# A transformer's last block on one core: the gate's norm applied behind its products, a projection moved into expert passes, gate weights asked for earlier, the store in pieces

**Trace summary.** One profiled execution on the slowest core, in us unless ns is written; L12 is line 12 of the kernel. 1 busy time (PEld: TensorE's weight loads), 2 busy tenths in 40 slices (PEclk: granted clock), 3 DMA queues, 4 the chain that ended last, 5 costly groups with the idle time before them and its releaser, 6 DMA issues.

```text
span 2001.5 us, 30639 instructions
## 1 busy us (share of the span) xinstructions
PE 1856.7 (93%) x12066; PEld 1276.7 (64%) x12066; DVE 718.9 (36%) x1553; ACT 592.4 (30%) x1061; POOL 53.1 (3%) x71
## 2 busy tenths in 40 slices
PE   6989999999999998998999999999999999999967
PEld 4845899989899998967445444444444444444436
DVE  2663477556277644275211111101101101111124
ACT  3455355444255534365111111111111111111123
POOL 0000011000001101001000000000000000000000
PEclk8999999999999998989999999999999999999989
DMA  9637545455465553304999999999999999999960
GB/s 395 266 114 311 225 175 179 158 214 192 143 239 181 190 180 131 106 1 170 381 422 422 422 422 422 422 422 422 422 422 422 422 422 422 422 422 422 422 274 21
DMA packets 83938, 592.63 MB, mean 296 GB/s; under 512 B 9136, under 2 KB 11696, under 8 KB 12304
## 3 DMA queue, kind: packets, MB, share of 16 engines
q1 hardware_dynamic: 83424, 589.77, 73.5%
q10 hardware_dynamic: 432, 1.71, 0.2%
HBM read 590.39 MB, written 1.05 MB: 295 GB/s over the span
## 4 chain that ended last, share of the span: by engine, by line
PE 50%; DMA 29%; DVE 11%; ACT 6%; issue 3%; SPq 1%; ACTq 0%; DVEq 0%
DMA ring<-in_experts 28%; PE ps L2141 16%; DVE wd_lo L1042 6%; ACT wd_hi L644 4%; PE ps L1646 3%; PE ps L1660 2%; PE ps L2129 2%; PE ps L1656 2%; PE ps L1912 2%; PE ps L1913 2%; PE ps L1657 2%; PE ps L1918 2%; PE ps L1674 2%; PE ps L1707 1%; PE ps L1675 1%
## 5 line engine op out<-in xcount | busy, mean ns | idle before, releaser
L2141 PE MATMUL ps<-ring,A 128*64 128x512 f32 x3168 | 700.5, 595 | 52.3 <-ACT A L968 32.0
L2141 PEld LDWEIGHTS ps<-ring,A 128*64 128x64 f32 x3168 | 247.8, 137 | 481.0 <-issue 480.3
L1565 DVE TENSOR_TENSOR A<-ps,W 128x512 f32<-128x512 f32 x66 | 45.3, 687 | 791.5 <-PE ps L2169 791.5
L1042 DVE TENSOR_TENSOR wd_lo<-ring,wd_hi 128x2048 fp32r<-128x2048 f32 x103 | 235.6, 2290 | 195.4 <-ACT wd_hi L644 195.4
L1656 PE MATMUL ps<-aL_hi,wd_hi 128*128 128x256 f32 x1008 | 249.6, 285 | 2.7 <-ACT wd_hi L644 2.0
L1657 PE MATMUL ps<-aL_lo,wd_hi 128*128 128x256 f32 x1008 | 247.0, 283 | 0.0
L644 ACT ACTIVATE wd_hi<-ring 128x2048 fp32r<-128x2048 f32 x103 | 196.0, 1905 | 114.5 <-PE ps L1918 72.4
L1656 PEld LDWEIGHTS ps<-aL_hi,wd_hi 128*128 128x128 f32 x1008 | 193.2, 192 | 5.1 <-issue 3.8
L1657 PEld LDWEIGHTS ps<-aL_lo,wd_hi 128*128 128x128 f32 x1008 | 193.4, 192 | 0.2
L960 ACT ACTIVATE A<-ps 128x512 f32<-128x512 f32 x66 | 39.4, 598 | 477.8 <-PE ps L2141 477.8
L1660 PE MATMUL ps<-aL_hi,wd_lo 128*128 128x256 f32 x1008 | 144.8, 286 | 1.6 <-DVE wd_lo L1042 1.0
(11 more groups left out here) (312 smaller groups left out, 2014.6 us busy)
## 6 DMA issues: line engine op xcount, KB each, us to landing
ring<-in_experts SPq DMA_DIRECT2D x396, 1024.0 KB, 19.9
ring<-in_weights SPq DMA_DIRECT2D x162, 1024.0 KB, 5.0
hT<-in_x SPq DMA_DIRECT2D x1, 1024.0 KB, 7.5
hT<-in_ctx SPq DMA_DIRECT2D x1, 1024.0 KB, 18.1
out<-aT SPq DMA_DIRECT2D x1, 1024.0 KB, 3.9
tab<-in_tables ACTq DMA_DIRECT2D x1, 768.0 KB, 6.7
A<-in_tables SPq DMA_DIRECT2D x1, 548.0 KB, 6.0
tab<-in_tables ACTq DMA_DIRECT2D x1, 528.0 KB, 6.1
```

The costliest lines, as they stand in the source:

```text
L1042: dve.tensor_tensor(wd_lo[:, b], cell(PLAN[name]["first"][k]["cell"]), wd_hi[:, b].bitcast(F32), ALU.subtract).then_inc(split_lo, 1)
L2141: mm = pe.matmul(ps[h * CAP:(h + 1) * CAP, bank, :], x[:, k + c, :], w[:, c, h], start=(first and c == 0), stop=(last and c == 3))
```

**Old kernel.**

| what | value |
|---|---|
| times of the runs | 2011.41, 2012.80, 2005.14 us |
| the profiled execution: its own time, its span | 2003.34 us, 2001.5 us |
| TensorE busy / clock granted, mean | 93% / 0.982 |
| VectorE, ScalarE, GpSimd busy | 36%, 30%, 3% |
| adds of squares on GpSimd, 128x256, mean of one | 736 ns |
| DMA to the ring from the experts, in the chain that ended last | 28% of the span |
| the transfer of p (256 KB) issued at | 914.41 us |
| the first expert transfer issued at | 930.61 us |
| the last expert combination on TensorE | 1931.65 to about 1933.7 us |

**Task.**

```python
def rmsnorm(x, g):
    xf = x.astype(jnp.float32)
    y = xf * lax.rsqrt(jnp.mean(xf * xf, axis=-1, keepdims=True) + EPS)
    return (y * g.astype(jnp.float32)).astype(x.dtype)

# ...
        h = h + mix @ w_out[i]
        h = h + moe(rmsnorm(h, ln2[i]), w_router[i], b_router[i], w_up[i], b_up[i], w_down[i], b_down[i])
        h = h + (p[i] @ w_ple[i]) * jax.nn.sigmoid(rmsnorm(h, ln_ple[i]) @ w_ple_gate[i])
    return rmsnorm(h, ln_f)
```

**Change tried.**

- Norm 6: the gate's products now take the residual times the gain, split into hi and lo, without the factor per token; the factor 1/rms multiplies each product tile as it is read from PSUM. Squares are summed over chunks on GpSimd, and one product with the mean table remains per norm.
- p's projection: w_ple is loaded with p, and passes 1 to 8, now unrolled on TensorE and ScalarE, each end with one tile of it, copied to SBUF.
- Gate weights: asked for during the last pass, each with cells of its own. Two are rounded in the last pass.
- Norm 7: five chunks are scaled on VectorE, three on GpSimd; the store is made in three pieces.

Semaphores are merged besides. The core of the diff:

```diff
-            if name in ("moe", "w_ple"):
+            if name in ("moe", "gate"):
                 at = 0
...
             if name == "moe":
-                return moe["fed"], PASSES * MCELLS
+                return moe["fed"], (PASSES - 1) * MCELLS + 2 * (k // 2) + 2
...
@@ sync
-            sp.dma_start(hT[:, 0:2, T:TT], p_d).then_inc(p_in, 16)
+            sp.dma_start(pT, p_d).then_inc(p_in, 16)
+            sp.dma_start(hT[:, :, T:TT], wdense[PLAN["w_ple"]["source"]].rearrange("p (k n) -> p k n", k=KC)).then_inc(p_in, 16)
...
             expert_weights()
+            stream("gate")
             if_more(sp, more_weights)
-            stream("w_ple")
-            stream("gate")
-            sp.wait_ge(norm_scaled, NORMS[7]["scaled"])
-            sp.dma_start(out_d, aT_[:, 0:KC * T]).then_inc(out_done, 16)
-            sp.wait_ge(out_done, 16)
+            for signal, value, a, b in ((norm_scaled, NORMS[7]["scaled0"] + 3, 0, 3), (norm_scaled, NORMS[7]["scaled0"] + 5, 3, 5),
+                                        (ple_x, KC + 3, 5, 8)):
+                sp.wait_ge(signal, value)
+                sp.dma_start(out_d[:, a * T:b * T], aT_[:, a * T:b * T]).then_inc(out_done, 16)
+            sp.wait_ge(out_done, 48)
@@ gpsimd
+            def ple():
+                def add_square(acc, first, seen, c):
+                    pool.wait_ge(norm_sq, first + c + 1)
...
+                    pool.tensor_tensor(acc, sq4[:, 0, :] if c == 1 else acc, sq4[:, c % 4, :], ALU.add).then_inc(x_acc, 1)
+                for c in range(1, KC):
+                    add_square(norm6_acc, 8 * 6, KC - 1, c)
...
+                pool.wait_ge(norm_inv, 8)
+                for c in range(5, KC):
+                    pool.wait_ge(x_gained, 2 * KC + c - 4)
+                    pool.tensor_tensor(aL[:, c, :], aL[:, c, :], rstd[:, T:TT], ALU.mult).then_inc(ple_x, 1)
@@ scalar
+                    if last:
+                        for k in range(2):
+                            gate_round(k, split_hi)
                     act.wait_ge(moe["fed"], since(M, "fed") + (p + 1) * MCELLS)
                     act.activation(y, ps[:, 4, :], ACT.Copy).then_inc(moe["y"], 1)
+                    if tile is not None:
+                        act.wait_ge(pp_out, tile + 1)
+                        act.activation(oT2[:, tile, :], ps[:, 7, 0:T], ACT.Copy).then_inc(x_gained, 1)
...
+                    for p in range(TURNED):
+                        one(p, p, p - 1 if p else None)
+                    with act.Fori(TURNED, PASSES - 1) as p:
+                        one(p, p)
+                    one(PASSES - 1, PASSES - 1, last=True)
...
             def ple():
+                for k in range(2, 4):
+                    gate_round(k, split_hi)
+                for c in range(KC):
+                    act.wait_ge(h_updated, H_UPDATES["w_out"] + c + 1)
+                    act.activation(aL_hi[:, c, :], hT[:, c, 0:T], ACT.Copy, scale=vec("ln_ple", c, c + 1)).then_inc(norm_hi, 1)
...
+                    act.activation(sq4[:, c % 4, :], hT[:, c, 0:T], ACT.Square).then_inc(norm_sq, 1)
+                bring_in(ACT.Sqrt, 0)
+                act.wait_ge(norm_sum, 8 * 6 + 8)
+                act.activation(rstd[:, 0:T], ps[:, 3, T:TT], ACT.Sqrt, bias=eps[:, 0:1]).then_inc(norm_root, 1)
+                bring_in(ACT.Sigmoid, 1)
...
@@ vector
+            def gate_split(k, signal):
+                dve.tensor_tensor(g_lo[:, k], cell(k), g_hi[:, k].bitcast(F32), ALU.subtract).then_inc(signal, 1)
             def ple():
+                for n in range(KC + 1):
+                    if n < KC:
+                        dve.tensor_tensor(hT[:, n, 0:T], ps[:, n // 2, (n % 2) * T:(n % 2 + 1) * T], hT[:, n, 0:T], ALU.add).then_inc(h_updated, 1)
+                    if n:
+                        c = n - 1
+                        dve.wait_ge(norm_hi, x["split0"] + c + 1)
+                        dve.scalar_tensor_tensor(out=aL_lo[:, c, :], in0=hT[:, c, 0:T], scalar=vec("ln_ple", c, c + 1),
+                                                 in1=aL_hi[:, c, :].bitcast(F32), op0=ALU.mult, op1=ALU.subtract).then_inc(norm_lo, 1)
+                for k in range(2, 4):
+                    dve.wait_ge(split_hi, split_count("gate", k))
+                    gate_split(k, split_lo)
...
+                    if n < KC:
+                        dve.wait_ge(ple_proj, n + 1)
...
+                        dve.tensor_tensor(ple_buf(0, n), ps[:, gate_bank(n), 0:T], rstd[:, 0:T], ALU.mult).then_inc(ple_t, 1)
@@ tensor
+                    if tile is not None:
+                        pe.wait_ge(p_in, 32)
+                        for k in range(2):
+                            mm = pe.matmul(ps[:, 7, 0:T], w_ple(k, tile), pT[:, k, :], start=(k == 0), stop=(k == 1))
+                        mm.then_inc(pp_out, 1)
...
-                    with pe.Fori(1, PASSES) as p:
+                    for p in range(1, TURNED):
+                        one(p, p, tile=p - 1)
+                    with pe.Fori(TURNED, PASSES) as p:
                         one(p, p)
...
             def ple():
-                for n in range(4):
-                    project_p(n)
-                first_tiles([ps[:, t, T:TT] for t in range(4)], "gate", (0, 1), ple_proj)
-                for n in range(4, KC):
-                    pe.wait_ge(ple_x, n - 3)
-                    project_p(n)
-                    split_tile(ps[:, n % 4, T:TT], "gate", n // 2, n % 2, aL_hi, aL_lo, ple_proj)
+                pe.wait_ge(split_hi, split_count("gate", 1))
+                for c in range(KC):
+                    pe.wait_ge(norm_lo, x["split0"] + c + 1)
+                    for n in range(4):
+                        high(n, c)
+                for n in range(2):
+                    low(n)
+                pe.wait_ge(x_acc, 2 * KC - 2)
+                pe.matmul(ps[:, 3, T:TT], table("mean"), norm6_acc, start=True, stop=True).then_inc(norm_sum, 8)
...
```

More of the change, by code:

```diff
@@ L97 @@
         ("down0", 0, 11), ("ada", 40, 4), ("sc_in", 0, 12), ("sc_out", 0, 4), ("ada", 44, 4), ("up1", 0, 22), ("down1", 0, 11),
-        ("w_in", 0, 11), ("cmp", 0, 2), ("w_out", 0, 4), ("moe", 0, CELLS), ("w_ple", 0, 1), ("gate", 0, 4)]
+        ("w_in", 0, 11), ("cmp", 0, 2), ("w_out", 0, 4), ("moe", 0, CELLS), ("gate", 0, 4)]
 def plan_weights():
@@ L150 @@
     _steps = KC * _x["T"] // T
-    _scaled += _steps
+    _scaled += _steps if _n != 6 else 0
     _split += _steps if _x["split"] else 0
@@ L396, in build @@
         w_out_done = sem("w_out_done")
-        nsa_root, nsa_inv = sem("nsa_root"), sem("nsa_inv")
-        x_gained, x_sq, x_acc, tok_sum, tok_root = (sem(n) for n in ("x_gained", "x_sq", "x_acc", "tok_sum", "tok_root"))
+        root_taken, nsa_inv = sem("root_taken"), sem("nsa_inv")
+        x_gained, x_sq, x_acc = (sem(n) for n in ("x_gained", "x_sq", "x_acc"))
         x_acc_at = sq[:, 0, 0:T]
@@ L471, in build, with w_ple, gate_bank, ple_buf @@
         ple_proj, ple_sig, ple_x = sem("ple_proj"), sem("ple_sig"), sem("ple_x")
+        pp_out, ple_t = sem("pp_out"), sem("ple_t")
+        again_hi, again_lo = sem("again_hi"), sem("again_lo")
+        pT = sq[:, 1, :].rearrange("p (k t) -> p k t", k=2)
+        TURNED = 9
+        def w_ple(k, n):
+            return hT[:, 4 * k + n // 2, T + n % 2 * P:T + n % 2 * P + P]
+        def gate_bank(n):
+            return (n + 4) % 8
+        def ple_buf(kind, n):
+            at = 256 + kind * 1024 + n % 4 * T
+            return W[:, at:at + T]
+        norm6_acc, norm7_acc = W[:, 0:T], W[:, 2816:3072]
         out_done = sem("out_done")
@@ L557, in expert_weights @@
                         load_cell(k, e)
-                sp.wait_ge(moe["fed"], PASSES * MCELLS)
             def more_weights():
@@ L564, in again @@
                         load_cell(k, e)
+                sp.wait_ge(split_lo, split_count("gate", 1))
+                for k in range(2, 4):
+                    sp.wait_ge(landed[k], PLAN["gate"]["first"][k]["landed"])
                 passes(sp, more, again)
                 sp.wait_ge(moe["fed"], since(more, "fed") + NE * LATER * MCELLS)
+                for k in range(4):
+                    sp.dma_start(ring[:, k * CELL:(k + 1) * CELL], wdense[PLAN["gate"]["source"] + k]).then_inc(landed[k], 16)
             expert_weights()
+            stream("gate")
             if_more(sp, more_weights)
-            stream("w_ple")
-            stream("gate")
-            sp.wait_ge(norm_scaled, NORMS[7]["scaled"])
-            sp.dma_start(out_d, aT_[:, 0:KC * T]).then_inc(out_done, 16)
-            sp.wait_ge(out_done, 16)
+            for signal, value, a, b in ((norm_scaled, NORMS[7]["scaled0"] + 3, 0, 3), (norm_scaled, NORMS[7]["scaled0"] + 5, 3, 5),
[3 more added lines that the diff above has]
+            sp.wait_ge(out_done, 48)
         @block.gpsimd
@@ L602, in square_sums @@
                     pool.tensor_tensor(x_acc_at, oT2[:, 0, :] if c == 1 else x_acc_at, oT2[:, c, :], ALU.add).then_inc(x_acc, 1)
```

(164 more changed lines are left out.)

35 lines of the change are left out of this document (18 added, 17 removed).

**After the run.** Faster: a run takes 1.1% less time than it did.

The changed kernel takes 1986.88 us in the median of four runs (1981.62 to 1989.62) against 2011.38 us; the ratio is 0.9886, 95% interval 0.9863 to 0.9908, so 24.5 us less.

The account below looks back on a forecast made before the run. The prediction took the kernel as DMA-bound (422 GB/s) ahead of the last expert pass's end, with the change acting behind it. Savings of 20 + 3.5 + 5 = 28.5 us from 2011.4 gave 1983 us, range 1973 to 1996.

Parts of the forecast that it names:

- First product 20 us earlier: Behind the last expert pass: the gate's first product starts near 1937.4 instead of 1957.45 us, 20 us less.
- Products 3.5 us shorter: Gate products in the tail: 26.9 us become about 23.4 without the four projections of 0.87 us between them.
- The end 5 us shorter: From the last gate product to the end: 17.1 us become an estimated 12, so 5 less.
- The forecast's lesser risk: At the gate's first products: new waits between ScalarE and VectorE could spread them and return 5 us; no chance given separately.
- Two small products added to each of the expert passes 1 to 8 vanish in the wait for weights: In eight expert passes: about 0.9 us a pass of added products should vanish, the kernel there being DMA-bound.
- The rival: In eight unrolled passes: instruction fetches through saturated DMA stall TensorE over 4 us each, giving 2023 us; slower had chance 0.03.

**Why the prediction came out right, and which of its steps missed.**

The time was forecast as 1983 us (1973 to 1996), faster by 28.5 us; the measured 1986.88 us is 24.5 us faster. The tail, the part of the trace behind the last copy of an expert result, is 24.7 us shorter (69.97 to 45.30). The largest step of the forecast was right in its cause and its size; the two smaller ones were forecast as 8.5 us together and gave 3.9, which the wide range took in. The main cause is the wait ahead of the gate's first product: it stood 25.9 us behind ScalarE's last copy of an expert result, and stands 5.2 us behind it now, which gives 20.7 us.

- **First product 20 us earlier, as its weights are there and no norm stands ahead of it: right, it was 20.7.** Its two halves were tested by putting each back. With the gate weights asked for only behind the last pass, the tail grew by 11.9 us (1995.99 us median, ratio to the kernel before 0.9934); with the norm ahead of the products again, by 9.1 us (1992.59 us, ratio 0.9920). The first product itself came 10.9 and 10.7 us later in these two. Neither change alone is enough: weights are waited for 12.4 us when asked for late, and the squares, root, reciprocal and scaling fill 11.7 us when they come first.
- **Products 3.5 us shorter, as four projections leave: they became 1.7 us shorter.** The projections do leave; with them put back in the tail it was 6.4 us longer. But the forecast took 0.12 us a product throughout and left out the one product with the mean table that the change puts among them (0.43 us). After 1.3 us at 0.12 us each, some 16 products ran at 0.21 us, about 1.5 us more in all; the granted clock was 0.66 from 1944.3 to 1949.3 us. TensorE had stood idle for some 3 us between the last combination and the first product. Before, the products of squares, which the gate waited for, met the low clock (0.76 in their 10.5 us), and the gate's products had 1.00. The forecast's lesser risk, that waits between ScalarE and VectorE spread the first products, did not come: TensorE was busy for 4.92 of those 5.00 us.
- **The end 5 us shorter, by an estimate of 12 us for it: mis-sized, it measured 14.9 us, so 2.2 us shorter.** Half of the 2.9 us is in the last scaling. The estimate had it fall to 2.2 us by sharing it between VectorE and GpSimd. Five chunks on VectorE beside three on GpSimd took 3.56 us, against 3.25 us for eight on VectorE alone. The rest is about 0.8 us behind the last scaling (3.8 us where near 3 was estimated), 0.4 us for a copy on ScalarE that stands ahead of the table load, and smaller sums. With all eight on VectorE the end fell to 13.15 us and the tail by 1.8 us. The Trainium skill, in "SBUF — State Buffer", section "SBUF: two separate sides", says that VectorE instructions with two SBUF inputs and GpSimd instructions that read SBUF compete for one pair of ports, which one of them holds for a whole instruction. The trace agrees that they compete: the five instructions on VectorE took 0.94 us in the median and the shortest 0.47, where each of eight alone took 0.48.
- **Two small products added to each of the expert passes 1 to 8 vanish in the wait for weights: right in effect, wrong in reason.** These passes don't wait for weights; they follow each other at 28.66 us, where DMA-bound ones take 29.82. TensorE waits there for ScalarE to copy the expert result ahead of the next pass, and the projection lies in that gap. Unrolled passes without projection took 28.41 us, so it costs 0.25 us of its 0.86. None of that reached the end, as DMA moves 421 or 422 GB/s in these passes too and sets the pace from about pass 9 on: from the copy of pass 0 to the last copy the changed kernel took 944.2 us, and one without projections in its passes 944.3.
- **The rival, unrolled passes that stall for instructions by over 4 us each: did not occur.** Unrolled passes, each with a projection, follow each other as the looped ones without did (28.66 us). The unrolling did cost something: from the copy of pass 0 to the last copy five unrolled kernels took 943.9 to 944.3 us and two looped ones 942.3 and 942.6, so 1.3 to 2.0 us in all instead of 40. By the profile's queue lines instruction packets rose from 59 to 69 (0.97 to 1.13 MB), which explains 0.4 us at 422 GB/s; where the rest comes from stays open. The Trainium skill, in "Runtime: NRT & Kernel Launch", section "Instruction fetch mechanics", says that instructions are fetched in blocks of 16 KiB; 1.13 MB in 69 packets agrees.
- **Not forecast: the profiled execution reached its tail 7.7 us later,** 2.5 us by its dense part and 5.1 us in the expert stretch. Of the 5.1 us, 2.0 belong to the unrolling, by the comparison above. The other 3.2 stand in pass 0 and go with the granted clock: lower in the first 60 us of that stretch (0.83 and 0.94, against 0.89 and 1.00). What it does is seen in DMA, 310 GB/s against 354 in the second half of it. Whether the change itself makes the low clock longer there isn't shown: in one trace each, four of the five unrolled kernels had less than 0.89 and 1.00, and neither looped one. The 2.5 us of the dense part can't be put down to the change either, as other kernels with the same front reached the first expert request anywhere from 928.7 to 938.7 us.

**What to carry to other kernels.**

When a stage starts with a request for weights and a norm, both must leave the way: ask for the weights as soon as cells come free in the stage before, and let a factor per row follow the products. With either left out, about half of the 20.7 us is lost. Put extra products where TensorE waits for another engine's copy, and look per pass for which wait that is, as a stage can be TensorE-bound at first and DMA-bound later. Before sharing elementwise work between VectorE and GpSimd, time both together. Ordering the stores by when their pieces are ready may gain up to 1 us here; it was not tried alone.

**What the runs showed of the hardware.**

- VectorE and GpSimd hinder each other on 128x256 float32 with two SBUF inputs: 3.56 us for five chunks beside three (2.45 us) on GpSimd, 3.25 us for eight alone. A single instruction took up to 1.05 us beside GpSimd and 0.48 alone. It shows in the residual additions too: 0.94 us beside a GpSimd instruction, 0.42 alone.
- A low clock at the start of a DMA-bound stretch was paid in full: in two unrolled kernels pass 0 ended 61.2 us behind the first request at granted clocks of 0.83 and 0.94, and 58.0 us at 0.89 and 1.00; the 3.2 us were still there 32 passes on. Three more kernels between these clocks ended it at 59.7 us.
- Unrolling a stretch that DMA holds gained nothing: it shortened an early pass from 28.66 to 28.41 us, and the stretch still grew by 1.3 to 2.0 us.
- Idle TensorE ahead of a short tail can cost twice, the idle time and a low clock just behind it: sixteen projection products that follow 2.3 us of idle time took 5.41 us, where sixteen at the later pace of 0.86 us for four take 3.4.
